# Attention output on one core: heads held with tokens on partitions, the norm's root put into the diagonal that turns them

### Which function is being tuned?

```python
def rms_norm(x, g):
    x32 = x.astype(jnp.float32)
    y = x32 * lax.rsqrt(jnp.mean(x32 * x32, axis=-1, keepdims=True) + EPS)
    return (y * g.astype(jnp.float32)).astype(x.dtype)
...
def diff_attn_core(q, k, v, lam):
    s = jnp.einsum('bqhcd,bkhcd->bhcqk', q.astype(jnp.float32), k.astype(jnp.float32))
    p = jax.nn.softmax(s * (1.0 / math.sqrt(HEAD_DIM)), axis=-1)
    a = p[:, :, 0] - lam * p[:, :, 1]
    return jnp.einsum('bhqk,bkhe->bqhe', a.astype(v.dtype), v)
...
def diff_head_out(o, sub_g, w_o, lambda_init):
    b, n = o.shape[:2]
    o = rms_norm(o, sub_g) * (1.0 - lambda_init)
    return o.reshape(b, n, V_WIDTH) @ w_o
```

### What was edited?

The values of one unit are now multiplied with the turned weights as the stationary operand, so that 128 tokens lie on the partitions and the head's 128 columns along the free axis. The copy out of PSUM and the square work on a unit of 128 by 128, and the square gives its row sum by accum_out, one number for each token. The root is taken on a few columns. DVE multiplies the identity by these columns (o_diag), and the product of a head with this diagonal (o_turn) both scales the tokens and turns the head back to features on partitions. ACT and DVE make the two parts from PSUM, with the norm's gain as their scale. The o_sum and o_spread products and o_full are gone; the output product's pairs are in another order; the splits of two weight slabs move behind the units.

```diff
@@ -635,9 +637,22 @@
 
             return 4 + 2 * (n % 2)
 
-        def value_bank(h):
-
-            return 2 if h < EARLY_HEADS else 4 + h - EARLY_HEADS
+        def value_bank(n):
+
+            return 2 if n < UNITS - 2 else 4 + n - (UNITS - 2)
+
+        def unit_tokens(n):
+
+            return oT[:, n * P:(n + 1) * P]
+
+        def root_rows(h):
+
+            return qk[:, h * QKW + SEQ:h * QKW + 2 * SEQ]
+
+        def unit_sums(part, i):
+
+            first, last = ((0, EARLY_UNITS), (EARLY_UNITS, UNITS))[i]
+            return tr[:, part * UNITS + first:part * UNITS + last]
 
         def q_scale(n):
 
...
@@ -1287,28 +1299,28 @@
                 h, q = n // 2, n % 2
                 act.wait_ge(S["at_done"], n + 1)
                 if h >= 2:
-                    act.wait_ge(S["o_done"], h - 1)
+                    act.wait_ge(S["o_done"], n - 3)
                 dst = aTs[h % 2][:, :].rearrange("p (k n) -> p k n", k=4)[:, :, q * P:(q + 1) * P]
                 nc.scalar.activation(dst, bank(3).rearrange("p (k n) -> p k n", k=4), ACT.Copy).then_inc(S["at_copied"], 1)
 
-            def o_square(h):
-
-                act.wait_ge(S["o_copied"], h + 1)
-                nc.scalar.activation(qk[:, h * QKW:h * QKW + SEQ], oT[:, h * SEQ:(h + 1) * SEQ], ACT.Square).then_inc(S["on_sq"], 1)
+            def o_square(n):
+
+                act.wait_ge(S["o_copied"], n + 1)
+                h, q = n // 2, n % 2
+                nc.scalar.activation(qk[:, h * QKW + q * P:h * QKW + (q + 1) * P], unit_tokens(n), ACT.Square, accum_out=tr[:, n:n + 1]).then_inc(S["on_sq"], 1)
 
             def o_root(i):
 
                 act.wait_ge(S["on_var"], 2 * i + 2)
-                x = slice(i * SEQ, (i + 1) * SEQ)
-                nc.scalar.activation(tq[late_tiles(i), x], tr[late_tiles(i), x], ACT.Sqrt).then_inc(S["on_rstd"], 1)
+                nc.scalar.activation(unit_sums(3, i), unit_sums(2, i), ACT.Sqrt).then_inc(S["on_rstd"], 1)
 
             def o_hi(h):
-                act.wait_ge(S["on_full"], h + 1)
-                nc.scalar.activation(chunk(nhi, h, part=slice(0, SEQ)), oT[:, h * SEQ:(h + 1) * SEQ], ACT.Copy).then_inc(S["on_hi"], 1)
-
-            last = 2 * HEADS - 1
+                act.wait_ge(S["on_turned"], h + 1)
+                nc.scalar.activation(chunk(nhi, h, part=slice(0, SEQ)), bank(TURN_BANK[h % TILES], SEQ), ACT.Copy, scale=gqk[:, 0:1]).then_inc(S["on_hi"], 1)
+
+            last = UNITS - 1
             exps(0)
-            for n in range(2 * HEADS):
+            for n in range(UNITS):
                 if n in KEEP_AT:
                     keep_v(*KEEP_AT[n])
                 if n < last:
...
@@ -1316,18 +1328,24 @@
                 if n == last:
                     o_root(0)
                 turned_copy(n)
-                if n in V_SPLIT_AT:
+                if n in V_SPLIT_AT and n < last - 1:
                     split_after(*V_SPLIT_AT[n])
-                if n % 2 and 3 <= n < last:
-                    o_square((n - 3) // 2)
-            o_square(EARLY_HEADS)
+                if n >= 3:
+                    o_square(n - 3)
+            o_square(UNITS - 3)
             o_hi(0)
-            o_square(EARLY_HEADS + 1)
-            for h in range(1, 4):
-                o_hi(h)
+            o_square(UNITS - 2)
+            o_hi(1)
+            o_square(UNITS - 1)
+            o_hi(2)
             o_root(1)
-            for h in range(4, HEADS):
-                o_hi(h)
+            o_hi(3)
+            split_after(3, 0)
+            o_hi(4)
+            o_hi(5)
+            split_after(3, 1)
+            o_hi(6)
+            o_hi(7)
             plain("wo", squares=(2, SEQ), late=mod_late(2, 0, 2))
             norm_root(2, SEQ)
             ffn("l0f2", SEQ, squares=(3, SEQ), late=mod_late(3, 2, 0))
...
@@ -2005,60 +2023,61 @@
                 link(v.tensor_scalar(e0, e0, rinv[:, 2 * q:2 * q + 1], None, ALU.mult))
                 v.scalar_tensor_tensor(out=e0, in0=e1, scalar=rsum2[:, 2 * q + 1:2 * q + 2], in1=e0, op0=ALU.mult, op1=ALU.add).then_inc(S["a_done"], 1)
 
-            def o_copy(h):
-                dve.wait_ge(S["o_done"], h + 1)
-                v.tensor_copy(oT[:, h * SEQ:(h + 1) * SEQ], bank(value_bank(h), SEQ)).then_inc(S["o_copied"], 1)
+            def o_copy(n):
+                dve.wait_ge(S["o_done"], n + 1)
+                v.tensor_copy(unit_tokens(n), bank(value_bank(n), P)).then_inc(S["o_copied"], 1)
 
             def o_inverse(i):
 
-                x = slice(i * SEQ, (i + 1) * SEQ)
-                part = late_tiles(i)
-                dve.wait_ge(S["on_ss"], i + 1)
-                v.tensor_scalar(tq[part, x], bank(4 if i else 2, SEQ, SEQ, parts=part), 1.0 / P, EPS, ALU.mult, ALU.add).then_inc(S["on_var"], 1)
+                dve.wait_ge(S["on_sq"], (EARLY_UNITS, UNITS)[i])
+                v.tensor_scalar(unit_sums(1, i), unit_sums(0, i), 1.0 / P, EPS, ALU.mult, ALU.add).then_inc(S["on_var"], 1)
                 dve.wait_ge(S["on_var"], 2 * i + 1)
-                v.reciprocal(tr[part, x], tq[part, x]).then_inc(S["on_var"], 1)
-
-            def o_full(h):
-                o = oT[:, h * SEQ:(h + 1) * SEQ]
-                dve.wait_ge(S["on_spread"], h + 1)
-                v.scalar_tensor_tensor(out=o, in0=o, scalar=gqk[:, 0:1], in1=bank(6 + h % 2, SEQ), op0=ALU.mult, op1=ALU.mult).then_inc(S["on_full"], 1)
+                v.reciprocal(unit_sums(2, i), unit_sums(1, i)).then_inc(S["on_var"], 1)
+
+            def o_diag(h):
+
+                dve.wait_ge(S["on_rstd"], 1 if 2 * h < EARLY_UNITS else 2)
+                v.tensor_tensor(root_rows(h).rearrange("p (q n) -> p q n", q=2), const("ident").unsqueeze(1).to_broadcast([P, 2, P]),
+                                tr[:, 3 * UNITS + 2 * h:3 * UNITS + 2 * h + 2].unsqueeze(2).to_broadcast([P, 2, P]), ALU.mult).then_inc(S["on_diag"], 1)
 
             def o_lo(h):
                 dve.wait_ge(S["on_hi"], h + 1)
-                v.tensor_tensor(chunk(nlo, h, part=slice(0, SEQ)), oT[:, h * SEQ:(h + 1) * SEQ], chunk(nhi, h, part=slice(0, SEQ)).bitcast(F32), ALU.subtract).then_inc(S["on_lo"], 1)
-
-            last = 2 * HEADS - 1
+                v.scalar_tensor_tensor(out=chunk(nlo, h, part=slice(0, SEQ)), in0=bank(TURN_BANK[h % TILES], SEQ), scalar=gqk[:, 0:1],
+                                       in1=chunk(nhi, h, part=slice(0, SEQ)).bitcast(F32), op0=ALU.mult, op1=ALU.subtract).then_inc(S["on_lo"], 1)
+
+            last = UNITS - 1
             dve.wait_ge(S["qk_rstd"], 2)
             rows_max(0)
             rows_max(1)
-            for n in range(2 * HEADS):
+            for n in range(UNITS):
+                if n >= 3:
+                    o_copy(n - 3)
                 weights(n)
                 if n + 2 <= last:
                     rows_max(n + 2)
-                if n % 2 and 3 <= n < last:
-                    o_copy((n - 3) // 2)
                 if n in V_SPLIT_AT and n < last - 1:
                     split_after(*V_SPLIT_AT[n])
             o_inverse(0)
-            o_copy(HEADS - 2)
-            o_full(0)
+            o_copy(UNITS - 3)
+            o_diag(0)
+            o_diag(1)
+            o_copy(UNITS - 2)
+            o_diag(2)
+            o_lo(0)
+            o_copy(UNITS - 1)
+            o_lo(1)
+            o_diag(3)
+            o_lo(2)
+            o_diag(4)
+            o_inverse(1)
+            o_lo(3)
+            o_diag(5)
             split_after(3, 0)
-            o_full(1)
-            o_lo(0)
-            o_copy(HEADS - 1)
-            o_full(2)
-            o_lo(1)
+            o_lo(4)
+            o_diag(6)
+            o_lo(5)
+            o_diag(7)
             split_after(3, 1)
-            o_full(3)
-            o_lo(2)
-            o_inverse(1)
-            o_full(4)
-            o_lo(3)
-            o_full(5)
-            o_lo(4)
-            o_lo(5)
-            o_full(6)
-            o_full(7)
             o_lo(6)
             o_lo(7)
 
...
@@ -2828,33 +2847,28 @@
                     ins = pe.transpose(bank(3, P, kc * P), ee[:, 2 * q * BOTH + kc * P:2 * q * BOTH + (kc + 1) * P], const("ident"))
                 ins.then_inc(S["at_done"], 1)
 
-            def values(h):
-
+            def values(n):
+
+                h, q = n // 2, n % 2
                 pe.wait_ge(evacuated, U * v0 + 2 * (h // 2) + 2)
-                pe.wait_ge(S["at_copied"], 2 * h + 2)
-                if 1 <= h < EARLY_HEADS:
-                    pe.wait_ge(S["o_copied"], h)
+                pe.wait_ge(S["at_copied"], n + 1)
+                if 1 <= n < UNITS - 2:
+                    pe.wait_ge(S["o_copied"], n)
                 for kc in range(4):
-                    ins = pe.matmul(bank(value_bank(h), SEQ), vv[:, kc * D + h * P:kc * D + (h + 1) * P], aTs[h % 2][:, kc * SEQ:(kc + 1) * SEQ],
+                    ins = pe.matmul(bank(value_bank(n), P), aTs[h % 2][:, kc * SEQ + q * P:kc * SEQ + (q + 1) * P], vv[:, kc * D + h * P:kc * D + (h + 1) * P],
```

(68 more changed lines are left out.)

### What does the profiler show before the change?

The page is one execution under the profiler, slowest core; times in us unless marked ns, Lnnn a source line. Parts: engine busy times, 40 slices in busy tenths (PEclk is TensorE's granted clock), DMA queues, the critical chain, the costliest instruction groups (busy, mean ns, idle before and its releaser), DMA issues.

```text
span 1889.5 us, 31556 instructions
## 1 busy us (share of the span) xinstructions
PE 1828.6 (97%) x12123; PEld 1600.3 (85%) x12123; DVE 1352.8 (72%) x1966; ACT 948.9 (50%) x1476; POOL 0.2 (0%) x4
## 2 busy tenths in 40 slices
PE   4999999999999899999999999999999989999997
PEld 3777777776877799999999999999998977777786
DVE  5788999986686766677666666677777763337797
ACT  3325665764345554455445554465555443336675
POOL 0000000000000000000000000000000000000000
PEclk8999999999999999999999999999999989999999
DMA  9857997977411366756665456656655437779894
GB/s 326 238 177 234 286 285 236 296 238 221 118 56 46 91 176 179 200 174 178 182 198 165 135 168 179 199 167 176 170 144 169 146 134 267 269 282 356 297 361 193
DMA packets 516044, 383.21 MB, mean 203 GB/s; under 512 B 13769, under 2 KB 473170, under 8 KB 515794
## 3 DMA queue, kind: packets, MB, share of 16 engines
q1 hardware_dynamic: 515408, 381.25, 65.0%
q10 hardware_dynamic: 514, 0.30, 0.1%
HBM read 380.45 MB, written 1.05 MB: 202 GB/s over the span
## 4 chain that ended last, share of the span: by engine, by line
PE 86%; DVE 5%; DMA 3%; ACT 2%; SPq 2%; issue 1%; DVEq 0%; ACTq 0%
PE ps L2491 18%; PE ps L2493 18%; PE ps L2492 17%; PE ps L3174 3%; PE ps L3176 3%; PE ps L3175 3%; PE ps L2504 2%; PE ps L2505 2%; PE ps L2506 2%; PE ps L3204 2%; PE ps L3202 2%; PE ps L3203 2%; PE ps L3190 1%; DMA modw<-in_w_mod 1%; SPq L782 1%
## 5 line engine op out<-in xcount | busy, mean ns | idle before, releaser
L2491 PE MATMUL ps<-nhi,hi 128*128 128x258 f32 (+2 forms) x1920 | 588.6, 307 | 0.3 <-DVE lo L1553 0.3
L2493 PE MATMUL ps<-nhi,lo 128*128 128x258 f32 (+2 forms) x1920 | 587.3, 306 | 0.0
L2492 PE MATMUL ps<-nlo,hi 128*128 128x258 f32 (+2 forms) x1920 | 585.3, 305 | 0.0
L1553 DVE TENSOR_TENSOR lo<-raw,hi 128x1024 fp32r<-128x1024 f32 (+2 forms) x388 | 460.7, 1189 | 107.5 <-ACT hi L1030 106.7
L1030 ACT ACTIVATE hi<-raw 128x1024 fp32r<-128x1024 f32 (+2 forms) x388 | 395.5, 1024 | 229.6 <-PE ps L2493 174.9
L2491 PEld LDWEIGHTS ps<-nhi,hi 128*128 128x128 f32 x1920 | 363.8, 189 | 26.4 <-issue 7.6
L2493 PEld LDWEIGHTS ps<-nhi,lo 128*128 128x128 f32 x1920 | 363.0, 189 | 16.9
L2492 PEld LDWEIGHTS ps<-nlo,hi 128*128 128x128 f32 x1920 | 362.9, 189 | 16.3
L2491 PE MATMUL ps<-hhi,hi 128*128 128x256 f32 (+1 forms) x576 | 177.3, 308 | 0.0
L2492 PE MATMUL ps<-hlo,hi 128*128 128x256 f32 (+1 forms) x576 | 176.6, 307 | 0.0
L2493 PE MATMUL ps<-hhi,lo 128*128 128x256 f32 (+1 forms) x576 | 176.6, 307 | 0.0
(11 more groups left out here) (423 smaller groups left out, 2942.4 us busy)
## 6 DMA issues: line engine op xcount, KB each, us to landing
raw<-in_ffn_w_gu SPq DMA_DIRECT2D x176, 512.0 KB, 4.7
modw<-in_w_mod SPq DMA_DIRECT2D x56, 1024.0 KB, 7.4
raw<-in_ffn_w_d SPq DMA_DIRECT2D x64, 512.0 KB, 4.3
raw<-in_w_in SPq DMA_DIRECT2D x36, 512.0 KB, 4.6
mod_early<-in_w_mod SPq DMA_DIRECT2D x16, 1024.0 KB, 10.3
raw<-in_w_exp_gate SPq DMA_DIRECT2D x32, 512.0 KB, 6.6
raw_more<-in_w_exp_gate SPq DMA_DIRECT2D x32, 512.0 KB, 7.9
raw<-in_w_exp_up SPq DMA_DIRECT2D x32, 512.0 KB, 7.6
```

What stands on the lines that cost most here:

```text
L1553: v.tensor_tensor(lo[:, s], raw[:, s], hi[:, s].bitcast(F32), ALU.subtract).then_inc(lo_ready, 1)
L2491: pe.matmul(bank(u, T), w_hi(u, k), h_, start=(k == 0), stop=False)
L2492: pe.matmul(bank(u, T), w_hi(u, k), l_, start=False, stop=False)
L2493: ins = pe.matmul(bank(u, T), w_lo(u, k), h_, start=False, stop=(k == nk - 1))
```

### How fast was the old version?

| what | value |
|---|---|
| time, median of 3 | 1891.87 us |
| the profiled execution: its own time, its span | 1891.25 us, 1889.5 us |
| TensorE busy (PE) | 1828.6 us, 97% of the span |
| DVE busy, ACT busy | 1352.8 us (72%), 948.9 us (50%) |
| share of PE in the chain that ended last | 86% |
| last turn of the weights (unit 15) starts | 619.53 us |
| first pass of the output product | 625.76 us |
| its second round starts | 646.62 us |

### What was predicted before the run?

TensorE was taken to bound the stretch up to the last unit and what follows the tail; 1.5 us of work, 3 of waits and 0.8 of clock sum to about 5.3 us less: 1886.5 us, range 1883.0 to 1891.0.

### What happened to the run time?

The edit hardly moved the run time (-0.43%).

The changed kernel took 1884.28 us (median of 6 runs, 1881.47 to 1886.36) beside 1892.07 us before (6 runs, 1889.61 to 1893.73): 7.8 us less, a ratio of 0.9957 with a 95% interval of 0.9946 to 0.9969.

The account below looks back on a forecast made before the run.

Parts of the forecast that it names:

- which way, and that the gain is in the tail: Whole kernel: about 5.3 us less, mostly behind the last unit; faster by over 0.2% given 0.68.
- the units do not change: Attention units: twice as many value products at half the width, equal or up to 1 us more.
- The strongest case against: 16 units: exposed weight loads, accumulator reads and small copies cost 5 us, 1896.5 us; slower by over 0.2% given 0.06.
- TensorE's work, 1.5 us less: On TensorE: sums (2.3 us) and spreads (4.2) go, turns add 4.0, values up to 1; net about 1.5 us less.
- the waits: TensorE behind the last unit: about 3 us of 5.9 us idle time for root and low parts goes.
- DVE's chain of 11 us: Between units and last head: diagonals, low parts, copies, splits pace eight pairs; TensorE still idle 2 to 4 us.
- the clock: Window from 630 us: about half of the 1.7 us lost to a 0.83 clock returns, 0.8 us.
- the order: Output product's first pairs: all eight heads come in order, with no break for a late batch; no separate size.

### Why the time fell, and where the prediction stood

The main cause of the measured 7.8 us: the new arithmetic (row sums for each token, short roots, no sums and spreads on TensorE) shortens the tail between the last attention unit and the second round of the output product, from 27.2 to 18.8 us in the traces. It takes away the waits of TensorE there (5.9 to 0.9 us) and some of its work, and with the waits goes a stretch of TensorE at half clock. That it is the arithmetic is shown by two runs: in the old order of splits, roots and pairs it still took 1885.3 us, and the old arithmetic in the new order took 1892.7. That waits bring half clock is shown by another: with 33 useless products put into the waits of the kernel before it took 1888.6 us instead of 1892.4.

How much of the gain is the clock is less sure. In the tails of the two traces it is 1.7 of 8.4 us. By the mean clocks of the timed runs, reckoned as the span times (1 - clock), it is 3.5 us (24.5 us a run lost before, 21.0 after, standard error 0.9), with 4.4 us left at full speed (1865.9 to 1861.5); the kernel with filled waits, at 20.8, lost no more than the changed one. The two accounts can't be added: waits of 5.0, work of 1.7 and clock of 3.5 make 10.2 us, more than was measured. The loss reckoned from the mean clock is a high estimate, since within one kernel's runs 1 us more of it goes with 0.54 us more of the span. So the clock's share lies at some 1.7 to 3.5 us; the 3.8 us that the useless products saved have an interval of 1.5 to 5.1 us and do not settle it.

- **Right: which way, and that the gain is in the tail.** 1886.5 us (1883.0 to 1891.0) was predicted, 1884.28 measured; 5.3 us of gain forecast, 7.8 measured.
- **Right: the units do not change.** Equal or up to 1 us more was forecast for the value products at half width; the 16 units took 73.4 us before and 73.3 after. Two things cancel in them: 1.06 us of sums are gone, and the waits for DVE grew from 2.2 to 3.0 us. A unit's four products of 128 columns take 1.06 us, a head's four of 256 took 1.99 us. The strongest case against, 5 us lost there by weight loads and accumulator reads, did not come (its 1896.5 us should have been 1896.9, as 1891.9 and 5): ScalarE reads 16 accumulators at 194 ns each and has the room for it.
- **Right in size, in part by luck: TensorE's work, 1.5 us less.** Of the tail's 8.4 us, 1.7 are left when waits and clock are taken off. But the forecast counted all sums (2.3 us) and up to 1 us against it for the half-width values. Three quarters of the sums' instructions ran among the units, where taking them out bought no time, and the 1 us of the values did not come either; the two misses nearly cancel.
- **Too small: the waits.** 3 of the 5.9 us were to go, because DVE's chain of 11 us would leave TensorE idle for 2 to 4 us. DVE's chain was sized rightly (from the first diagonal at 622.03 to the end of the last low part at 633.66 us, 11.6 us). What was missed is that value products, turns and pairs fill that time: 0.9 us idle, so 5.0 us went. The reading behind it was also off: the second batch of the root held up one pair, that of head 3, for 2.5 us; the other 1.5 us stood behind the late spreads of heads 6 and 7, 8 us after that root was done.
- **Too small: the clock.** Half of the 1.7 us seen in the one trace was expected, 0.8 us. The trace after has no such stretch in the tail (1.7 us), and the timed runs give up to 3.5 us. The one profiled execution of before was a mild one: clock 0.990 against a mean of 0.987 over 25 runs.
- **Wrong in its reason: the order.** The prediction also drew on all eight heads coming in one row. With the old arithmetic in the new order the kernel took 1892.7 us, as long as before (the waits fell from 5.9 to 4.0 us), and the new arithmetic in the old order took 1885.3 us, with 2.9 us of waits. Most of the waits go because of what the arithmetic removes, in good part the two reciprocals over 256 columns at 1.75 us each: with reciprocals of that length put back into the changed kernel TensorE waited 3.5 us for diagonals instead of 0.9, a stretch at half clock was there again, and it took 1885.7 us.

How the 4.4 us at full speed divide is less sure: long roots put back cost 1.7 us of it, eight turns doubled (3.3 us more of busy time) 2.3, the old order 0.4, each a difference with a standard error of 0.8 to 1 us. What each missing sum and spread is worth was not tried by itself.

The Trainium skill ("TensorE: Matmul & The Clock Gate", "A second HAM failure mode: psum-queue depth-cycling") says that frequent short idle spells between groups of products can send the clock back and forth between its two levels. This case's runs agree as far as they go: no wait in the tail before was longer than 2.5 us, and filling two of them removed the stretch at half clock there.

### What carries over to other kernels?

Where a norm's sum can be had along the free axis, its root shrinks from rows to columns, and a reciprocal of 256 columns on the path (1.75 us) becomes one of 4 or 12 (0.2 us); the scale can then ride in the diagonal of a product that turns the tile anyway. Price short waits of TensorE twice, once as idle time and once as the half clock that they may bring behind them, and take the clock from many timed executions, not from the one that was profiled. To learn whether the clock costs time, fill the waits with useless products: if the time falls, it did.

### What did the runs show of the hardware that was not expected?

- More work made the kernel faster: with 33 products more in TensorE's waits the kernel before took 3.8 us less (interval 1.5 to 5.1).
- Fewer waits did not save clock: in the new order with the old arithmetic TensorE waited 4.0 us instead of 5.9 in the tail, and stood at half speed for 10.2 us instead of 3.4. That is one execution of each; over the timed runs the clock's loss was 26.1 us against 24.5, which is not clear of noise (standard error 0.8).
- Weight loads do not get cheaper with fewer rows: the spreads' loads of 32 by 128 took 182 ns in the mean, the value products' of 128 by 128 took 190, while the sums' of 128 by 32 took 108. The Trainium skill ("TensorE: Matmul & The Clock Gate", "LDWEIGHTS (loading the stationary operand)") says that the number of columns sets a load's time, not that of rows, and the trace agrees.
